# Three bf16 products in place of one f32 product for the attention output's sums of squares

## What was changed

Every f32 square is split into three parts, each of which is held exactly in bf16. The upper half of the f32 word, read in place through a bf16 view with a stride of two, is the first. VectorE subtracts it from the square (`og_r`, kept in the memory of `HIN`); the upper half of that rest is the second; a second VectorE subtraction writes the third as bf16 into the memory of the attention scores. TensorE adds up three bf16 products with ones in one bank in place of the f32 product. VectorE does the subtractions of both chunks between `z` and `srf`, or in stage 9 behind the MLP's eight products that stand there. `ss` waits for the split in place of the square. Two further waits protect the reused memory: the write of `HIN` and the second download of MLP weights wait for `ss`.

```diff
+        og_hi = [fl(OG + i * 2048, 1024, BF16)[:, 1:1024:2] for i in range(2)]
+        og_r = [fl(HIN + i * 2048, 512) for i in range(2)]
+        og_mid = [fl(HIN + i * 2048, 1024, BF16)[:, 1:1024:2] for i in range(2)]
+        og_lo = attm
...
+        ones_b = ones_f.bitcast(BF16)[:, 1:256:2]
...
             def ss(m, n):
                 for k in range(nk(m)):
-                    e.wait_ge(sem("a_osq"), CH(m) + k + 1)
+                    e.wait_ge(sem("d_lo"), CH(m) + k + 1)
...
-                    e.matmul(pbs[bank][:, :], lhsT=ones_f, rhs=og[k], start=True, stop=True).then_inc(sem("p_ss"), 1)
+                    e.matmul(pbs[bank][:, :], lhsT=ones_b, rhs=og_hi[k], start=True, stop=False)
+                    e.matmul(pbs[bank][:, :], lhsT=ones_b, rhs=og_mid[k], start=False, stop=False)
+                    e.matmul(pbs[bank][:, :], lhsT=ones_b, rhs=og_lo[k], start=False, stop=True).then_inc(sem("p_ss"), 1)
...
                     wait_pos(e, "d_u", 2 * n)
+                    wait_pos(e, "p_ss", CH(n - 1))
...
+            def split(m, k):
+                e.wait_ge(sem("a_osq"), CH(m) + k + 1)
+                e.tensor_tensor(out=og_r[k], in0=og[k], in1=og_hi[k], op=ALU.subtract).then_inc(sem("d_r1"), 1)
+                e.wait_ge(sem("d_r1"), CH(m) + k + 1)
+                e.tensor_tensor(out=og_lo[k], in0=og_r[k], in1=og_mid[k], op=ALU.subtract).then_inc(sem("d_lo"), 1)
...
                     for f in range(4, 12):
                         act2(0, f)
+                if G:
+                    for k in range(nk(m)):
+                        split(m, k)
                 if P:
                     srf(n, 0)
...
-                        e.wait_ge(sem("p_o"), 17)
+                        e.wait_ge(sem("p_ss"), 17)
                         download(2)
```

More of the change, by code:

```diff
@@ L250, in build_program @@
                   "a_sb", "a_km", "a_sq2", "a_n2l", "a_n2", "a_b2", "a_rl", "a_sqf", "a_fl", "a_nf"]
-        names += ["d_gw", "d_wgz", "d_gz", "d_nbg", "d_sil", "d_mod", "d_vec", "d_att", "d_S", "d_Sb", "d_scan", "d_u", "d_z", "d_sr", "d_nm", "d_q", "d_k", "d_om", "d_yc", "d_out",
+        names += ["d_gw", "d_wgz", "d_gz", "d_r1", "d_lo", "d_nbg", "d_sil", "d_mod", "d_vec", "d_att", "d_S", "d_Sb", "d_scan", "d_u", "d_z", "d_sr", "d_nm", "d_q", "d_k", "d_om", "d_yc", "d_out",
                   "d_t", "d_km", "d_sadd", "d_n2", "d_n2t", "d_n2s", "d_a", "d_res", "d_rt", "d_y"]
```

## The program it belongs to

```python
def rmsnorm(x, g):
    y = xf * lax.rsqrt(jnp.mean(xf * xf, axis=-1, keepdims=True) + EPS)
    return (y * g).astype(x.dtype)

def mixer(h, ...):
    proj = h @ w_in
    q, k, v, gz, r, bg, cg, hin = jnp.split(proj, idx, axis=-1)
    ...
    o, gla_new = gla_recurrence(q, k, v, logd, gla_state)
    o = rmsnorm(o.astype(h.dtype), gla_norm_g.reshape(GLA_HEADS, GLA_DV))
    o = o.reshape(b, L, GLA_WIDTH) * jax.nn.silu(r)
    ...                                   # short conv: yc = bg * z
    out = jnp.concatenate([o, yc], axis=-1) @ w_out
```

## Where the time went without the edit

| what | value |
| --- | --- |
| time, median of 3 runs | 881.04 us (880.5 to 881.13) |
| the profiled execution | 890.69 us, span 889.1 us on its slowest core (core 6) |
| spans of the 8 cores | 872.9 to 889.1 us |
| mean granted TensorE clock | 0.981 to 0.986 on cores 0 to 5, 0.958 and 0.957 on cores 6 and 7 |
| busy in the span | PE 813.7 us (92%), DVE 408.3 us (46%), ACT 315.9 us (36%), POOL 235.5 us (26%) |
| chain that ended last | PE 79%, DMA 12%, POOL 2%, DVE 2%, ACT 2% |
| PE idle ahead of `ss` (L426) | 4.7 us over 17 products |

### Its profile

One profiled execution on the slowest core, in us unless ns is written; L12 is line 12 of the kernel. 1 busy time (PEld: TensorE's weight loads), 2 busy tenths in 40 slices (PEclk: granted clock), 3 DMA queues, 4 the chain that ended last, 5 costly groups with the idle time before them and its releaser, 6 DMA issues.

```text
span 889.1 us, 16966 instructions; the slowest of 8 cores (872.9 to 889.1 us)
## 1 busy us (share of the span) xinstructions
PE 813.7 (92%) x6093; PEld 565.7 (64%) x6102; DVE 408.3 (46%) x863; ACT 315.9 (36%) x624; POOL 235.5 (26%) x254
## 2 busy tenths in 40 slices
PE   0267999999899999899999999999999999999995
PEld 0145888888677777656655656565656565665884
DVE  0324757658739573834323632353144515431622
ACT  1033534623635333533333442244135313521411
POOL 4422454443345443302231021112102120202001
PEclk9999999999988888889999999999999999999998
DMA  9999966283231404898892300030002001100101
GB/s 158 192 173 210 176 158 101 82 179 96 97 98 49 143 20 88 137 190 141 195 161 50 143 2 1 1 142 1 1 36 107 2 1 58 62 1 1 72 2 48
DMA packets 22594, 79.47 MB, mean 89 GB/s; under 512 B 2160, under 2 KB 13296, under 8 KB 15984
## 3 DMA queue, kind: packets, MB, share of 16 engines
q0 software_dynamic: 5328, 37.78, 26.1%
q1 hardware_dynamic: 17184, 40.60, 13.2%
HBM read 96.04 MB, written 20.12 MB: 131 GB/s over the span
## 4 chain that ended last, share of the span: by engine, by line
PE 79%; DMA 12%; issue 2%; POOL 2%; DVE 2%; ACT 2%; another core or an unknown queue 1%; DVEq 0%; POOLq 0%; ACTq 0%; SPq 0%
PE pb L528 24%; PE pb L546 22%; PE pb L286 16%; PE pb L463 7%; DMA mem<-w_in 5%; DMA mem<-w_down 4%; PE pb L327 3%; DMA x1d<-mem 2%; PE pb L426 2%; DMA mem<-x1d 1%; PE pb L316 1%; PE pb L299 1%; PE pb L556 1%; POOL mem L1256 0%
## 5 line engine op out<-in xcount | busy, mean ns | idle before, releaser
L528 PE MATMUL pb<-mem 128*128 128x384 bf16 (+1 forms) x1536 | 243.0, 320 | 0.0
L546 PE MATMUL pb<-mem 128*128 128x384 bf16 (+1 forms) x1536 | 237.6, 317 | 1.6 <-DMA mem<-w_down 1.6
L528 PEld LDWEIGHTS pb<-mem 128*128 128x128 bf16 x1536 | 151.5, 99 | 90.4 <-issue 2.5
L546 PEld LDWEIGHTS pb<-mem 128*128 128x128 bf16 x1536 | 150.1, 98 | 88.2 <-issue 2.9
L286 PE MATMUL pb<-mem 128*128 128x256 bf16 (+1 forms) x1440 | 168.0, 279 | 12.0 <-DMA mem<-w_in 10.8
L286 PEld LDWEIGHTS pb<-mem 128*128 128x128 bf16 x1440 | 139.4, 102 | 39.0 <-issue 19.4
L1120 DVE SCALAR_TENSOR_TENSOR mem<-pb,mem 128x384 bf16<-128x384 f32 (+1 forms) x192 | 102.2, 535 | 127.1 <-ACT mem L703 127.1
L703 ACT ACTIVATE mem<-pb 128x384 f32<-128x384 f32 (+1 forms) x192 | 90.1, 472 | 138.9 <-PE pb L528 90.9
L1132 DVE SCALAR_TENSOR_TENSOR mem<-pb,mem 128x384 f32<-128x384 f32 (+1 forms) x40 | 23.6, 591 | 145.2 <-PE pb L546 145.2
L710 ACT ACTIVATE mem<-mem 128x384 f32<-128x384 f32 (+1 forms) x48 | 24.2, 504 | 176.4 <-DVE mem L1132 142.4
L1346 POOL TENSOR_TENSOR mem<-mem 128x384 f32<-128x384 f32 (+1 forms) x36 | 34.3, 952 | 143.5 <-ACT mem L710 143.5
(11 more groups left out here) (130 smaller groups left out, 703.1 us busy)
## 6 DMA issues: line engine op xcount, KB each, us to landing
mem<-w_ada POOLq DMA_DIRECT2D x12, 1024.0 KB, 17.0
mem<-xpT SPq DMA_DIRECT2D x8, 1024.0 KB, 10.6
mem<-w_up POOLq DMA_DIRECT2D x8, 1024.0 KB, 13.9
mem<-w_down POOLq DMA_DIRECT2D x8, 1024.0 KB, 23.8
mem<-x1d SPq DMA_DIRECT2D x5, 1536.0 KB, 7.0
yT<-mem SPq DMA_DIRECT2D x10, 768.0 KB, 3.5
mem<-w_in POOLq DMA_DIRECT2D x6, 1024.0 KB, 56.6
x1d<-mem SPq DMA_DIRECT2D x10, 512.0 KB, 4.4
```

The lines of the kernel that those rows point to most:

```text
L528: ins = e.matmul(pbs[f % 4][:, 0:T], lhsT=w[:, kc, :], rhs=h2T[b % 2][:, kc, 0:T], start=(kc == 0), stop=(kc == 7))
L546: ins = e.matmul(pbs[4 + g % 3][:, 0:T], lhsT=w[:, k, :], rhs=aT[:, k, 0:T], start=(k == 0), stop=(k == 31))
```

## Measured

Change in run time: +3.5%.

The changed kernel takes 1.0353 times as long as before, with a 95% interval of 1.031 to 1.0395. On the 881.04 us of before that is 912 us, 31 us more. The ratios leave out executions in which a whole die ran at a clearly lower granted clock than the other. So the change costs about 25 us where no pair of cores falls back. Why two cores did in those two runs, and whether the change has a part in it, no run here shows.

The account below looks back on a forecast made before the run. TensorE was taken to bound the mixing stages, with VectorE's gapless stretch in the way; losses of 14.5 (stages 1 to 5), 1 (6), 5 (7 and 8) and 3 (9), about 23 us, gave 903 us, range 895 to 911.

Parts of the forecast that it names:

- stage 6: The mixing stage with one chunk: predicted to lose 1 us.
- A regular stage loses 2.9 us.: Mixing stages 1 to 5: VectorE's four subtractions delay everything behind them by 2.9 us each, 14.5 us in all.
- Stages 7 and 8 lose 5 us together, since a lower clock gives TensorE slack.: Mixing stages 7 and 8: a lower clock leaves some slack, so each loses 2 to 2.9 us, 5 together.
- The many short waits might also cost some granted clock.: TensorE's new short waits might lower its granted clock; no size was given.
- Stage 9 loses 3 us.: Stage 9: the splits wait for the MLP product ending at 401.15 us, while TensorE is there at 399.7; 3 us lost.
- Nothing behind gives it back.: Behind the mixing stages: the MLP is bound by TensorE alone, so none of the about 23 us is recovered.
- The products save 0.22 us a chunk, 3.8 us in all, and 877 us if VectorE's work is hidden.: TensorE's sums: three bf16 products save 3.8 us over 17 chunks; 877 us if waits are hidden, chance of faster 0.03.

## Review

### Why the prediction had the cause right and the size too small

**The main cause.** The change made the kernel slower because it puts 2.9 us of new work a stage on VectorE, between the short convolution and the normalisation of the attention output, in a stretch where VectorE had no gap and TensorE hardly any slack behind it. The trace shows four subtractions from 182.48 to 185.35 us in one stage, and TensorE's waits for them: 30.3 us over the kernel on one core. With the split and its wait kept and the f32 product put back the kernel took 912.5 us against 886.0 before (ratio 1.0286), as much as the change itself when it was measured again (908.9 against 884.3, 1.0288). With three bf16 products kept and the split left out it took 886.75 us against 886.0 (0.9999). The prediction named this cause.

**The size.** Its terms add up to 23.5 us, which it rounded to 23, and it gave 903 us, in a range to 911. Measured were 31 us in the first comparison, about 912 us, and 25 us in the second. What took the first comparison past the range were two runs in which cores 0 and 1 had a granted clock of 0.95 and took 911 to 916 us, while the other six took 901 to 907; the prediction had no term for that, and its cause stays open. Between the profiled runs, core 3 lost 24.4 us. That this is so near the 23.5 is luck: one term was far too small, one cost had no term, and other steps erred the other way (stage 6 among them, 0.5 us and not 1).

- *A regular stage loses 2.9 us.* At a granted clock of 1.00 it lost 2.45 (34.85 to 37.3). The prediction took its reading from stage 4, where the output projection had no slack left; there the stage did go from 34.8 to 37.6 us. In the others there was about 0.4 us between the end of GpSimd's product and the moment at which TensorE needs it (in stage 2 of before, 148.30 and 148.71 us), and the stage grew by the wait at the sums and no more. At full clock this term was too high, by about 2 us over five stages. On core 3 the five stages lost 15.8 us all the same, since the clock fell in three of them.
- *Stages 7 and 8 lose 5 us together, since a lower clock gives TensorE slack.* This is the step that failed. They lost 10.8 us on core 3. The lower clock had been read off core 6, one of the two cores that ran at 0.81 there; the others had a granted clock of 1.00 in stage 7 and had no such slack: on core 3 the output projection of stage 7 already waited 0.97 us for GpSimd before the change. The product also waited much longer than in stages 1 to 4: 3.6 us at once in stage 7 and 6.6 in stage 8, because in stage 8 the convolution ends when the sums had been done before, and the split comes only then. With the split made in the same place and not waited for, the two stages lost 3.2 and 0.3 us on core 3 and not 5.0 and 5.8, so in stage 8 it is the wait at the sums, with the clock behind it, that costs.
- *"The many short waits might also cost some granted clock."* It was said and given no price, so it is the second step that failed. At the 3.63 us wait of stage 7 the granted clock was 0.60 and 0.55 in two stretches of 4 us on core 0, and 512 columns took 0.43 us and not 0.22. That is the half clock, 1.2 GHz. In stage 1, measured again, a core at a mean granted clock of 1.00 took 37.2 us and one at 0.96 took 38.9. In stages 2 to 4 the clock fell behind the waits of 2.0 to 2.2 us in 7 of 24 cases (8 cores, 3 stages), in 7 when it was measured again, in none before and in none where the longest wait was 1.9 us. With the same work moved ahead of the convolution, so that in stages 1 to 4 the parts are there when TensorE comes, stage 7 took 37.4 instead of 37.9 to 39.6, and the kernel 903.2 us against 908.9 for the change beside it. Those 5.7 us are what the place of the split costs. On core 3 the two kernels differ by 3.3 us in stages 1 to 7, in the stages whose mean granted clock was below 1.00 with the change, and by 3.0 in stage 8, where a shorter wait and the clock come together and no run parts them. The other 19 us (903.2 against 884.3) are there with VectorE's work in either of the two places tried. The Trainium skill, "TensorE: Matmul & The Clock Gate", section "What's actually happening", says that the gate passes either half or all of the pulses and that half is the state after idling; the two spacings of 0.43 and 0.22 us agree with the first, and the falls behind the waits of 3.63 us, on all eight cores, with the second. Why one core falls behind a wait of about 2 us and its neighbour doesn't, in the same stage, no run here shows.
- *Stage 9 loses 3 us.* From the output projection of stage 8 to the end of stage 9 core 3 lost 0.4 us (46.1 against 45.7), and the eight cores 2.3 on average (47.0 against 44.7).
- *Nothing behind gives it back.* Something did: the MLP behind stage 9 took 472.5 us on core 3 and not 477.0, and on the average of the cores 472.5 and not 475.7. Of TensorE's waits on core 3 before, these two are not in the list after (what was waited for: us, times, longest):

```profile
PE pb L504 <- POOL mem L1332: 2.3, 2, 2.0
...
PE pb L546 <- DMA mem<-w_down: 1.9, 2, 1.2
```

  They are waits for the sum over the second MLP block and for the down weights, 4.2 us together. A TensorE that comes later finds both ready, so part of what the stages lost was hidden again.
- *The products save 0.22 us a chunk, 3.8 us in all, and 877 us if VectorE's work is hidden.* The saving is real on TensorE: the stage without the split was 34.6 us and not 34.85. It never reached the end of the kernel (886.75 against 886.03): on core 3 what was saved up to stage 8, 1.1 us, was lost again behind it, in part in waits for GpSimd at the output projection (4.5 us against 3.7). So even with the split for nothing there was no gain. The 0.86 us of the f32 product is four times the 0.21 of a bf16 one of the same columns. The Trainium skill, "FP8 and Floating Point Precision", section "TensorE Precision Notes", counts four passes for true FP32, and the rows agree.

That VectorE's added time alone is enough, without any wait at the sums, was shown by a run in which the split was made and the f32 product did not wait for it: 902.0 us against 886.0, with the same 37.3 us stages. On the slowest core TensorE then stood before the second half of the B projection, the one behind the sums (8.8 us in 8 waits), and before the output projection (6.5 us in 7). With one subtraction per chunk instead of two, and one product less, the kernel took 893.7 us against 886.0 and a stage 35.7.

### What to carry to other kernels

Before work is moved from the engine that bounds a kernel to one that is 46% busy, look at that engine in the one stretch in which it would do the work: here VectorE had no gap between the convolution and the normalisation, so 2.9 us of it became 2.45 us of every stage, to save 0.44 us of TensorE. Read such a stretch in several stages and on several cores, because the stage and the core that happen to be at hand may have a slack or a clock of their own. A new wait of TensorE also has a price beyond its length: here two waits of 1.3 and 1.0 us cost no granted clock, and one stop of 2 us did in 7 of 24 cases. So put the making of the operands where they are ready before TensorE comes.

### What the runs showed of the hardware that was not expected

A wait of 3.6 us in stage 7 went with a fall to half the clock on all eight cores, while the same VectorE work ahead of the convolution, with four waits of at most 1.7 us, kept 1.00 through the same stage on all eight. Waits of 2.0 to 2.2 us in stages 2 to 4 went with a fall in 7 of 24 cases, and waits of up to 1.9 us in none. A long wait is not all that a fall goes with: on core 1 before the change the granted clock was 0.57 from 96 to 100 us, behind 4 us with many 17-column matmuls and one wait of 0.85 us for a DMA. The granted clock of a regular stage with the change was 1.00 on some cores and 0.96 on others in the same run, and the stages differed by 1.0 to 1.7 us for it. A VectorE subtraction of the bf16 upper halves, read with a stride of two, from 512 columns of f32 took 0.68 to 0.69 us, whether it wrote f32 or bf16; the multiplication of two f32 operands of the same size, one of them in a PSUM bank, took 0.69.
